# An eight-core differential-attention block: both score maps in one pass, the order of rotations, jobs and copies changed

## The diff under test

- **Scores.** One call `scores(p-1)` at the top of the step computes both maps: 18 matmuls, alternately on rows 0 to 63 and 64 to 127 of the array, into 2560 PSUM columns of banks 0 to 4. Keys move to banks 5 and 6, queries to bank 4, transposes to banks 0 to 2. Both maxima follow each other, and so do both exponentials, which wait for both maxima.
- **Queries.** The product low weight x low activation is dropped: eight of the 16 matmuls of a query go from 256 to 128 columns.
- **Order of the pairs.** `query_sum(p+1)` comes at the end of step p, `difference(p-1)` ahead of `key(p, 1)` and right behind `key(p, 0)`, cut in two instructions (256 and 1024 columns). ScalarE's `copy_wT` comes ahead of `key_high(p, 1)`.
- **Jobs.** Three numbers a step; 38 jobs before the pairs, six of them between the segments of the front; pair 6 has seven (1, 1, 5), pair 7 none. So all are done a pair earlier, and the loads of `post_raw` may start then. `late_mods()` moves behind the last difference.
- **Front.** ScalarE copies the context's c row into PSUM for the 16 context dots and the latent's back for the jobs; all modulation of segments 2 to 4 is ScalarE's, eight rows a segment; `lam_in` and `c_ctx_row` move.
- **Stages.** Stage O accumulates in banks 5 and 6 and places two projection pieces ahead of the last transposes. The last maxima stand ahead of `out_norm(6)`, still behind `post_lo_upto(1)`. `pre_transposes` transposes a normed residual, half made by VectorE and half by ScalarE. `gate_row` transposes eight broadcast columns; the diagonals are gone.

```diff
-JOBS_V = 34
-JOBS_STEP = [(2, 4), (3, 3), (3, 3), (3, 3), (3, 3), (3, 3), (3, 3), (2, 2)]
+JOBS_V = 38
+JOBS_STEP = [(0, 2, 3), (1, 2, 3), (1, 2, 3), (1, 2, 3), (1, 2, 3), (1, 2, 3), (1, 1, 5), (0, 0, 0)]
...
-        cctx_row = at("c_ctx_row", [P, D], 192)
-        lamv = at("lam_in", [P, 4, DH], 174)
+        cctx_row = at("c_ctx_row", [P, D], 172)
...
-        s_ps = ps[:, 0:3 * HALF]
-        s_ps_last = ps[:, 3 * HALF:6 * HALF]
+        s_ps = [ps[:, e * TA:(e + 1) * TA] for e in range(2)]
...
-            sp.wait_ge(job_done, FIRST + 4)
+            sp.dma_start(lamv, a["lamv"]).then_inc(lam_in, 16)
+            sp.wait_ge(dot_done, FIRST + 4)
             for n in range(16):
                 load_job(n)
             sp.wait_ge(w_lo, 7)
-            sp.wait_ge(y_ready, NSEG)
-            sp.wait_ge(lam_sum, 2)
+            sp.wait_ge(c_changed, 1)
...
-            def scores(pair, e):
-                to = score_banks(pair, e)
-                if to is s_ps:
-                    wait(pe, exp_done, 2 * pair + e)
-                rows_ = slice(e * DH, (e + 1) * DH)
-                for lo, hi in K_CHUNKS:
-                    done = split_product(to[:, lo:hi], [(q_hl[rows_, 0], q_hl[rows_, 1], k_hl[rows_, 0, lo:hi],
-                                                           k_hl[rows_, 1, lo:hi])], True, True)
+            def scores(pair):
+                wait(pe, exp_done, 2 * pair)
+                places = {0: {2: 1024, 0: 0, 1: 512}, 1: {0: TA + 256, 1: TA + 768, 2: TA}}
+                for n, turn in enumerate(zip(places[0].items(), places[1].items())):
+                    for part in ((0, 0), (0, 1), (1, 0)):
+                        for e, (c, place) in enumerate(turn):
+                            if n == 2 and e == 1 and part == (0, 0):
+                                pe.wait_ge(s_first, pair + 1)
+                            rows_, (lo, hi) = slice(e * DH, (e + 1) * DH), K_CHUNKS[c]
+                            done = pe.matmul(ps[:, place:place + hi - lo], q_hl[rows_, part[0]], k_hl[rows_, part[1], lo:hi],
+                                             start=part == (0, 0), stop=part == (1, 0))
+                            if n == 0 and e == 0 and part == (1, 0):
+                                done.then_inc(s_first, 1)
                 done.then_inc(s_ready, 1)
             def query(p):
                 w = unit[2 * p % UNIT_SLOTS]
                 pe.wait_ge(w_lo, NWV + 2 * p + 1)
                 for k in range(KT):
-                    for part in range(2):
-                        done = pe.matmul(bank[5][:, 0:2 * P].rearrange("p (l t) -> p l t", l=2), w[:, part, k], h[:, 0, :, k, 0:P],
-                                         start=k == part == 0, stop=k == KT - 1 and part == 1)
+                    pe.matmul(bank[4][:, 0:2 * P].rearrange("p (l t) -> p l t", l=2), w[:, 0, k], h[:, 0, :, k, 0:P],
+                              start=k == 0, stop=False)
+                    done = pe.matmul(bank[4][:, 0:P], w[:, 1, k], h[:, 0, 0, k, 0:P], start=False, stop=k == KT - 1)
...
-            pe.wait_ge(v_ready, len(V_STEPS) - 1)
+            pe.wait_ge(v_ready, len(V_STEPS) - 2)
             query(0)
+            pe.wait_ge(v_ready, len(V_STEPS))
             for p in range(NPAIR):
                 if p >= 1:
                     pe.wait_ge(q_ready, p)
                     pe.wait_ge(k_lo, 2 * p)
                     pe.wait_ge(kctx_lo, p)
-                    scores(p - 1, 0)
+                    pe.wait_ge(q_read, p + 1)
+                    scores(p - 1)
                 key(p, 0)
-                if p >= 1:
-                    scores(p - 1, 1)
...
-                for half in range(2):
-                    done = pe.matmul(bank[gate_bank(s) + half], ones, diag[:, 4 * half:4 * half + 4], start=True, stop=True)
+                for k in range(KT):
+                    gate = G[:, s["s"] * KT + k:s["s"] * KT + k + 1].to_broadcast([P, P])
+                    done = pe.transpose(bank[gate_bank(s) + k // 4][:, k % 4 * P:(k % 4 + 1) * P], gate, ident)
...
-                        done = pe.matmul(pre_tile(k), x_res[:, k * P:(k + 1) * P], rstd_diag[:], start=True, stop=True)
+                        done = pe.transpose(pre_tile(k), yt[:, k * P:(k + 1) * P], ident)
...
-                    scores(last, 0)
-                    scores(last, 1)
+                    scores(last)
                     out_transpose(last - 1)
-                    pe.wait_ge(exp_done, 2 * last + 1)
-                    pe.wait_ge(o_lo, NPAIR - 2)
+                    pe.wait_ge(o_lo, 2)
                     piece_out(s, 0, o_hl)
+                    pe.wait_ge(o_lo, 4)
+                    piece_out(s, 1, o_hl)
                     pe.wait_ge(w_ready, NPAIR)
                     for ch in range(len(T_CHUNKS)):
                         transposes(last, ch)
                     gate_row(s)
                     values(last)
-                    piece_out(s, 1, o_hl)
+                    pe.wait_ge(o_lo, 6)
+                    piece_out(s, 2, o_hl)
...
+            def change_c(row_, dots):
+                act.wait_ge(dot_done, dots)
+                act.wait_ge(c_kept, 1)
+                act.activation(c_row_ps, row_[:], ACT.Copy).then_inc(c_changed, 1)
...
+            act.wait_ge(dot_done, FIRST)
+            act.activation(c_row[:], c_row_ps, ACT.Copy).then_inc(c_kept, 1)
             squares(2)
+            change_c(cctx_row, FIRST)
...
+            query_part(0)
+            for p in range(NPAIR):
                 if p >= 1:
                     exponentials(p - 1, 0)
+                    exponentials(p - 1, 1)
...
-                key_high(p, 1)
+                wait(act, s_ready, p)
+                act.activation(k_hl[:, 0, 2 * HALF:TA], key_bank(2)[:, 0:C], ACT.Copy).then_inc(kctx_hi, 1)
                 if p >= 1:
                     for ch in range(len(T_CHUNKS)):
                         copy_wT(p - 1, ch)
+                key_high(p, 1)
+                if p + 1 < NPAIR:
+                    query_part(p + 1)
...
+            def pre_normalize(s):
+                act.wait_ge(prstd_ready, 2 * s["s"])
+                act.activation(yt[:, HALF:D], x_res[:, HALF:D], ACT.Copy, scale=rstd).then_inc(xn_act, 1)
...
+            dve.wait_ge(c_changed, 1)
+            ctx_dots(0, 4)
             normalize(2)
-            modulate_first(2, 0, 4)
             square_sums(3)
-            ctx_dots(4, 8)
+            ctx_dots(4, 12)
             h_low(2, 0, 4)
             h_low(2, 4, 8)
             normalize(3)
-            modulate_first(3, 0, 4)
+            ctx_dots(12, 16)
+            dve.wait_ge(dot_done, NFIRST)
+            first_mods(modc, Ac, 0, KT)
             square_sums(4)
-            ctx_dots(8, 12)
+            dve.wait_ge(c_kept, 1)
+            for n in range(2):
+                job(n, c_row[:])
             h_low(3, 0, 4)
             h_low(3, 4, 8)
-            ctx_dots(12, 16)
-            dve.wait_ge(job_done, NFIRST)
-            first_mods(modc, Ac, 0, KT)
             normalize(4)
-            dve.wait_ge(mods_ready, KT // 2 + 1)
-            modulate_first(4, 0, 4)
+            for n in range(2, 6):
+                job(n, c_row[:])
+            h_low(4, 0, 4)
+            h_low(4, 4, 8)
+            dve.wait_ge(c_changed, 2)
             dve.wait_ge(lam_in, 16)
             for j in range(2):
                 dve.tensor_tensor_reduce(lamv[:, 2 * j], lamv[:, 2 * j], lamv[:, 2 * j + 1], 1.0, 0.0, ALU.mult, ALU.add,
                                          lams[:, j:j + 1]).then_inc(lam_sum, 1)
-            h_low(4, 0, 4)
-            h_low(4, 4, 8)
-            dve.wait_ge(c_copied, 1)
-            for n in range(JOBS_V):
+            for n in range(6, JOBS_V):
...
-                dve.scalar_tensor_tensor(out=w_diff[:], in0=prob1[:], scalar=coef, in1=prob0[:], op0=ALU.mult,
+                steps.did(dve.scalar_tensor_tensor(out=w_diff[:, T:TA], in0=prob1[:, 0:C], scalar=coef, in1=prob0[:, T:TA],
+                                                   op0=ALU.mult, op1=ALU.add))
+                steps.sync()
+                dve.scalar_tensor_tensor(out=w_diff[:, 0:T], in0=prob1[:, C:TA], scalar=coef, in1=prob0[:, 0:T], op0=ALU.mult,
                                          op1=ALU.add).then_inc(w_ready, 1)
...
+            def jobs_upto(end):
+                for n in range(emitted_jobs[0], end):
+                    job(n, c_row[:])
+                emitted_jobs[0] = max(emitted_jobs[0], end)
+            emitted_jobs = [done]
+            query_sum(0)
+            query_split(0)
             for p in range(NPAIR):
-                query_sum(p)
+                first = JOBS_V + sum(sum(n) for n in JOBS_STEP[:p])
                 if p >= 1:
                     maximum(p - 1, 0)
+                    maximum(p - 1, 1)
+                    query_split(p)
                 if p >= 2:
                     out_norm(p - 2)
-                for n in range(done, done + JOBS_STEP[p][0]):
```

(31 more changed lines are left out.)

130 lines of the change are left out of this document (54 added, 76 removed).

## The computation

```python
s = jnp.einsum('bqhd,bkhd->bhqk', qb, k) * scale          # 16 maps, 2 for each of 8 pairs
p = jax.nn.softmax(s, axis=-1).reshape(b, h2 // 2, 2, Q_BLOCK, -1)
w = (p[:, :, 0] - lam * p[:, :, 1])
return jnp.einsum('bhqk,bkhe->bqhe', w, v)
```

## Baseline

| | |
|---|---|
| median of 3 runs | 713.23 us (713.17 to 713.44) |
| the profiled execution's own time | 707.73 us |
| its span on the slowest core (6) | 705.9 us |
| spans of the eight cores | 675.5 to 705.9 us |
| mean granted TensorE clock of the cores | 0.957 (675.5 us) to 0.875 (705.9 us) |
| TensorE matmul, busy | 618.8 us (88%) |
| VectorE busy | 560.2 us (79%) |
| ScalarE busy | 329.9 us (47%) |
| GpSimd busy | 90.4 us (13%) |
| DMA | 161.74 MB, mean 229 GB/s |

### Profiler output for the unedited kernel

How to read it: one execution, slowest core, us unless ns; L and a number is a source line. 1 busy time by engine, 2 the same in 40 slices (tenths; PEclk the granted TensorE clock), 3 DMA queues, 4 the chain that set the end, 5 groups by cost and what they waited for, 6 DMA issues and landing times.

```text
span 705.9 us, 7449 instructions; the slowest of 8 cores (675.5 to 705.9 us)
## 1 busy us (share of the span) xinstructions
PE 618.8 (88%) x2720; PEld 507.4 (72%) x2720; DVE 560.2 (79%) x748; ACT 329.9 (47%) x414; POOL 90.4 (13%) x58
## 2 busy tenths in 40 slices
PE   5486979999689999988989398999988988999996
PEld 2265758888578897877877276888867766888885
DVE  3998889666788889989789487999987586878782
ACT  4456343213022232242232467777768446766750
POOL 0146001402202303302300110000000100000000
PEclk9999978888768889999999698999997866888887
DMA  8992501999944544543521999999999654999930
GB/s 250 341 335 102 178 1 39 308 321 308 313 171 150 178 149 149 179 152 147 149 90 61 296 329 329 332 341 342 347 327 340 233 190 167 305 341 343 356 144 30
DMA packets 32022, 161.74 MB, mean 229 GB/s; under 512 B 3441, under 2 KB 3825, under 8 KB 20721
## 3 DMA queue, kind: packets, MB, share of 16 engines
q1 hardware_dynamic: 29106, 150.77, 63.4%
q10 hardware_dynamic: 2880, 10.49, 4.4%
HBM read 160.72 MB, written 0.52 MB: 228 GB/s over the span
## 4 chain that ended last, share of the span: by engine, by line
PE 29%; DVE 28%; issue 23%; DMA 13%; ACT 5%; POOL 1%; ACTq 0%; SPq 0%; DVEq 0%; POOLq 0%
DMA ada_ring<-in_w_adaT 9%; PE ps L512 6%; PE ps L513 6%; PE ps L514 6%; DVE ada_ring L1094 5%; DVE ada_first L1094 4%; DMA post_raw<-in_w_post 3%; DVE post_split L1286 2%; PE ps L605 2%; DVE small L1204 2%; PE ps L589 2%; DMA ada_first<-in_w_adaT 2%; PE ps L590 2%; PE ps L591 2%; DVE rope_partner L1242 2%
## 5 line engine op out<-in xcount | busy, mean ns | idle before, releaser
L1286 DVE TENSOR_TENSOR post_split<-post_raw,post_split 128x2048 fp32r<-128x2048 f32 x82 | 184.2, 2287 | 32.4 <-ACT post_split L935 32.3
L935 ACT ACTIVATE post_split<-post_raw 128x2048 fp32r<-128x2048 f32 x82 | 153.6, 1910 | 24.5 <-DMA post_raw<-in_w_post 14.6
L512 PE MATMUL ps<-post_split,hT 128*128 128x512 f32 x208 | 89.4, 430 | 0.0
L513 PE MATMUL ps<-post_split,hT 128*128 128x512 f32 x208 | 87.0, 418 | 0.0
L514 PE MATMUL ps<-post_split,hT 128*128 128x512 f32 x208 | 86.7, 417 | 0.0
L589 PE MATMUL ps<-h_all,wqk_split 128*128 128x512 f32 (+1 forms) x192 | 73.8, 384 | 6.1 <-DVE rope_partner L1245 6.1
L512 PE MATMUL ps<-wv_split,h_all 128*128 128x512 f32 x160 | 69.4, 434 | 8.2 <-DVE h_all L1113 5.0
L590 PE MATMUL ps<-h_all,wqk_split 128*128 128x512 f32 (+1 forms) x192 | 72.0, 375 | 0.0
L591 PE MATMUL ps<-h_all,wqk_split 128*128 128x512 f32 (+1 forms) x192 | 71.9, 374 | 0.0
L1094 DVE CUSTOM_DVE_ANT_0 ada_ring<-ada_ring,c_row 128x1024 f32<-128x1024 f32 x46 | 65.6, 1455 | 4.9 <-DMA ada_ring<-in_w_adaT 4.8
L513 PE MATMUL ps<-wv_split,h_all 128*128 128x512 f32 x160 | 68.2, 426 | 0.0
(11 more groups left out here) (160 smaller groups left out, 1082.9 us busy)
## 6 DMA issues: line engine op xcount, KB each, us to landing
post_raw<-in_w_post SPq DMA_DIRECT2D x82, 1024.0 KB, 10.7
ada_ring<-in_w_adaT SPq DMA_DIRECT2D x80, 512.0 KB, 5.1
ada_first<-in_w_adaT SPq DMA_DIRECT2D x8, 1024.0 KB, 20.8
w_raw<-in_w_qk ACTq DMA_DIRECT2D x16, 512.0 KB, 4.2
x_seg<-in_x_segs SPq DMA_DIRECT2D x5, 1024.0 KB, 15.2
w_raw<-in_w_v SPq DMA_DIRECT2D x5, 512.0 KB, 14.1
row<-in_rows SPq DMA_DIRECT2D x4, 512.0 KB, 14.2
w_raw_wv<-in_w_v SPq DMA_DIRECT2D x2, 512.0 KB, 20.9
```

Of the source, the lines that this page charges most:

```text
L512: pe.matmul(acc_, x_hi, w_hi_, start=first and n == 0, stop=False)
L513: pe.matmul(acc_, x_hi, w_lo_, start=False, stop=False)
L935: act.activation(pws[:, q % PSPLIT, 0], praw[place][:], ACT.Copy).then_inc(p_hi, 1)
L1286: dve.tensor_tensor(pws[:, q % PSPLIT, 1], praw[PRAW_PLACE[q][0]][:], pws[:, q % PSPLIT, 0].bitcast(F32), ALU.subtract).then_inc(p_lo, 1)
```

## Expected

TensorE bound the stretch before the pairs, neither TensorE nor VectorE alone the pairs, TensorE and DMA the first FFN. Terms -9.0 -7.1 +2.8 -15.6 -1.5 -2.4 +2.0 = -30.8 took 713.2 to 682.4 us, range 666 to 698.

## Timing with the edit

Run time went down by 3.3%.

The kernel after takes **688.89 us** (median of 4 runs, 686.40 to 691.37) against 713.20 for the kernel before (4 runs, 710.95 to 713.44); the ratio is 0.9668, with a 95% interval of 0.9616 to 0.9720. The forecast was 682.4 in a range of 666 to 698. The profiled execution took 689.84 us; its slowest core (4) has a span of 688.0.

A forecast was written before the change was run, and what follows sets the result against it.

The forecast's parts named there:

- Direction and mechanism of the pairs: Steady pairs: VectorE becomes the bound, a pair goes from 26.5 to 25.1 us, five pairs -7.1.
- the stall: Steady pairs: VectorE's difference is stretched by GpSimd's weight splits, 3.5 us a pair.
- VectorE covers it: Scores in steady pairs: no gain from running both maps together would cost only 1.9 us, in the last pair.
- Front and first pair: Up to the first maximum: squares 1.7 us earlier, first key rotation's wait gone, first maximum 206.7 to about 197.7, -9.0.
- The wait of 6.08: Before the pairs: TensorE's wait for the first key rotation goes, -6.1 us, as the 32 jobs end near 172.
- Pair 6: Pair with seven jobs, the last five in a row: 31.6 us against 28.9, +2.8, with two idle pieces of about 2.7.
- Pair 7: Last pair to its maxima: no jobs, earlier loads, gates and norm behind the maxima; 32.6 to 17.0 us, -15.6.
- What is late next: Pair 7: the split of piece 0, still ahead of the maxima, ends about 1 us after the scores.
- Stage O: Last first maximum to the FFN's first transposes: two projection pieces fit the softmax wait, -1.5 us (0 to -4).
- Stage starts: Starts of three stages: sixteen matmuls of 3.86 us become eight transposes near 1.1; -0.8 each, -2.4.
- DMA: Weight stream: lead on the FFN about 0.7 piece smaller, returning in stage C's 4.96 us wait for weights, +2.0.
- The first FFN at a lower clock: Rival: denser TensorE ahead puts the first FFN on the lower clock, +13, 695; chance 0.17 shared with little pair gain.

The follow-up runs named there:

- Experiment 3: Kernel after with GpSimd's query and key weight splits on half the columns from the fourth unit on: 659.66 us, ratio 0.9479.
- Experiment 2: Kernel after with all nine score matmuls of map 0 ahead of the nine of map 1, not alternating: 675.37 us, ratio 0.9730.
- experiment 1: Kernel after with 34 jobs ahead of the pairs instead of 38 and four jobs back in pair 7: 675.07 us, ratio 0.9682.
- experiment 4: Kernel before with only the jobs changed, none in pair 7 and four moved into pairs 2 to 5: 702.28 us, ratio 1.0009.
- experiment 6: Kernel after with the transpose of pair 5's output moved behind the second key chunk of pair 7: 693.14 us, ratio 0.9645.
- experiment 7: Kernel after with pair 6's output norm ahead of the last maxima and one weight split less before the last low part: 692.64 us.
- experiment 5: Kernel after run again unchanged: 697.24 us against 719.76 for the kernel before, ratio 0.9686.
- experiment 9: Kernel before run again unchanged, for a second profile: 717.13 us.
- experiment 10: Kernel after run a third time unchanged: 697.91 us against 720.31 for the kernel before.
- experiment 8: Kernel after with the transpose moved in pair 7, stage O reordered, and pair 6's jobs as two, three, two: 691.81 us, ratio 0.9606.
- experiment 12: Kernel after with transpose, stage O and pair 6 job edits, plus 34 jobs ahead of the pairs instead of 38: 695.18 us, ratio 0.9631.

## Looking back

### Why the prediction was right, and where its steps failed

**Direction and mechanism of the pairs: right.** VectorE became the bound, the difference fell into GpSimd's splits, both maps ran at once. 25.1 was forecast and 24.56 measured; the stall was 0.93 + 2.03 = 3.0 instead of 3.5. Experiment 3 shows stall and bound. The base was less even than my 26.5: on the profiled core the first two pairs took 26.9, with TensorE busy 54.00 of 54 us at a clock of 0.80, and the others 26.26. Against 26.26 a pair gained 1.7, and the -10.1 of the table has some of that lower clock in it; the mean of the eight cores has -7.8. Experiment 2 shows that the two maps do gain from alternation, by 0.9 at full clock, and that "VectorE covers it" held only in part: without it the pairs lost 0.2 to 1.1 us each at clocks that cost the kernel after nothing.

**Front and first pair: right, and more than forecast on the mean of the cores.** There it is -11.5 for -9.0; the -6.2 of the profiled core comes from the latest first maximum of all 24 cores of the kernel after (187.9 to 200.5). I let the 32 jobs end at 172; they ended at 183.09 on that core, and between 174 and 176 on the mean, against 187.9 before. They still ran at the DMA's pace, with 24 to 25 us of waiting on the mean as before (30.7 on that core). The wait of 6.08 shrank to 3.52 on that core.

**Pair 6: right**, +2.9 for +2.8. Its idle came as three pieces of 2.2, 1.7 and 2.0, not two of 2.7.

**Pair 7: the gain was there, 3.6 too large** (4.4 on the mean). "All loads may start a pair earlier, so the 9.9 of idle goes" held (experiments 1 and 4). "What is late next" named the split; it was the transpose between TensorE's two key chunks, behind an output norm that waits for VectorE's late jobs and maxima (experiment 6).

**Stage O: the step that failed**, by 7.1. I wrote that gates and norm "move behind the maxima (-1.1)" and priced only what this took away ahead of them. The norm is what TensorE's first projection pieces wait for (3.33), and the low part behind two splits is what its last one waits for (4.33). With both places mended the stage takes 27.2, near the 26.1 forecast (experiment 7).

**Stage starts, -2.4: worth about nothing.** The transposes got shorter as forecast (3.86 to 1.12 and 1.45 in two rows), but TensorE's wait ahead of them grew, 3.29 to 4.31. From the start of that wait to the FFN's first projection it is 6.8 us before and 6.7 after.

**DMA, +2.0: worth nothing, and its place was misread.** The wait of 4.96 in stage C is 4.96 to 4.97 on every core of both first profiles, and on the slowest core of all the others. In the kernel after, VectorE and TensorE:

```profile
552.84 1.12 DVE L1431 SCALAR_TENSOR_TENSOR u_mixed<-ps,small,row 128x128 f32<-128x128 f32 x4 [0.17 <-ACT row L1084]
553.88 6.68 DVE L1309 TENSOR_TENSOR post_split<-post_raw,post_split 128x2048 fp32r<-128x2048 f32 x3
```

```profile
556.30 0.77 PE L508 MATMUL ps<-post_split,cmlpT 128*128 128x512 f32 x1 [4.96 <-DVE post_split L1309]
```

Three splits follow each other with no wait, so their weights had landed; the first stands behind the mixing of u in VectorE's order, and that is what TensorE waits for.

**The first FFN at a lower clock** was a rival at +13, and the profiled executions show +10.8. The mechanism that I gave it, a denser TensorE ahead, is not shown: each of the two kernels has executions with and without it (experiments 5, 9 and 10). It falls on both, and by the mean spans it takes nothing from the change.

**The sum: 27 us at equal clock against 30.8, and part of that nearness is luck.** By the start of the first FFN the forecast had 30.4 and the mean of the cores has 21.7. The rest of the 27, some 5, has no step that shows it. Behind that point the forecast had -0.4, and the profiled executions cannot be compared there: their mean clock was 0.91 and 0.91 before, and 0.87, 0.88 and 0.86 after. The profiled execution of before stood 5.5 below its median and that of after 1 above, which is why these two differ by 17.9 and the medians by 24.3.

**Open:** whether density moves the lower clock forward. The kernels of experiments 6, 7, 8 and 12 had 22 of 32 profiled cores over 108 us in the first FFN, the kernel after 14 of 24, the kernel before 4 of 16; but one kernel's executions range from none to all of eight.

### What to carry to other kernels

When an instruction is moved behind another, price also those that wait for it on the other engines: here two small VectorE instructions behind maxima and splits took back some 6 us (experiment 7), and jobs moved ahead of a rotation made TensorE start late (experiment 8). A load that is late because a queue ends late is bought with work moved earlier, and that work costs its place more than its duration once a ring of slots is at its pace. Compare stages from the marks of one engine, and over all cores of several executions: here the slowest core made the gain of the front look like half of what the mean has, and a dense stage differed by 14 us without any change.

### What the runs showed of the hardware

- The granted clock of the same stage of one kernel (430 to 504 us) was 0.81 to 0.85 on all eight cores in one execution and 0.95 to 1.00 in another. It came by pairs of cores (0 and 1, 2 and 3, ...), also within a die: in experiment 9 cores 0 and 1 ran the first FFN in 101 and 103 us and cores 2 and 3 in 116.
- The five pairs of the kernel after took 122.4 to 123.0 us on all 24 profiled cores, at clocks of 0.89 to 0.99: with VectorE as the bound a lower clock of TensorE cost nothing there. The kernel before took 128.2 to 132.7.
- At full clock eighteen matmuls on 64 rows each took 2.0 us with the halves alternating and 2.9 with nine of one half ahead of nine of the other, where two separate calls of nine had taken 1.94 each.
- A VectorE instruction of 1.28 us took 3.31 beside GpSimd's split, and the gain from halving the split (2.4 of GpSimd's time) was 1.87 a pair.
